# Low-rank keys from raw frames, 80 own frames, ten weight slots, and four groups of the up projection as split products with tokens in rows

### What is the reference?

```python
xn = rmsnorm(x, attn_pre_norm)                  # D = 1024, 512 prompt frames + 64 sample frames
h = xn @ w_in                                   # GLA q,k,v,low,r; DSA q,k,v; indexer q,k,w; two gates
log_a = log_sigmoid(g_low @ w_gla_gate_up + b) / 16
A = rmsnorm(gla(q, k, v, log_a)) * silu(g_r)
B = attention over the top-k keys by  sum_h w_h * relu(i_q_h . i_k)
y = (sigmoid(ga) * (A @ Wa) + sigmoid(gb) * (B @ Wb)) @ w_out
x = x + rmsnorm(y)
u = rmsnorm(x) @ w_up                           # 1024 x 5632
hc = conv_b + sum(conv_w[j] * u[t - 2 + j] for j in range(3))
x = x + rmsnorm((gelu(hc[:, :2816]) * hc[:, 2816:]) @ w_down)
```

### Which lines change?

Four parts. (1) `il` is a plain float32 product of the gained weights with the raw frames, taken as each quarter of the frames lands; the frames' remainders `xg_lo`, which overwrite the raw frames, are made after it has read them. The indexer's queries `iq` follow it, the second panel comes in two halves, the eight warming matmuls among the frames go, and the index dots follow the whole of `gk1`. (2) The core's frames are rounded up from 76 to 80 rows. (3) Three more slots, in room that other tiles have left. (4) Groups 2, 4, 6 and 8 of the up projection are split products with the tokens as rows (80 x 512), which ScalarE scales and copies, TensorE transposes back inside the next group, and ScalarE copies to `hbuf`. The `hi` and `lo` rows of such a group, four of each, are made one split group ahead.

```diff
-QN = -(-SEQ // (CORES - 1)) + HALO
+QN = -(-(-(-SEQ // (CORES - 1)) + HALO) // 16) * 16
-SLOTS = 7
+SLOTS = 10
+SPLIT = (2, 4, 6, 8)
...
@@ ScalarE
+            act.wait_ge(sem("x1_root"), 1)
+            nc.scalar.activation(x1_hi[:, :, :], x1t[:, :, :], ACT.Copy).then_inc(sem("x1_hi_made"), 1)
+            hi(f"up{SPLIT[0]}", 0, 2)
             for i in range(GROUPS):
+                if i in SPLIT:
+                    filled(act, f"ut{i}")
+                    nc.scalar.activation(ut[:, SPLIT.index(i) % 2, :], rows_of(f"ut{i}"), ACT.Copy, scale=x1_ms[:, 3:4]).then_inc(emptied(f"ut{i}"), 1)
                 if i >= 1:
                     gelu(i - 1)
                     u_hi_part(i - 1)
+                if i in SPLIT[:-1]:
+                    hi(f"up{i + 2}", 0, 4)
+                if i in SPLIT:
+                    filled(act, f"up{i}")
+                    act.wait_ge(sem("tail_saved"), 2 * (i - 1))
+                    nc.scalar.activation(hbuf[:, i % 2, :, HALO:], blocks(f"up{i}", w=QN), ACT.Copy).then_inc(emptied(f"up{i}"), 1)
                 act.wait_ge(sem("halo_set"), i + 1)
+                if i == GROUPS - 1:
+                    hi("down", *EARLY[i])
...
@@ VectorE
+            tt(il_gained[:, :]..., panels[0][:, 0:ROW * P]..., sm("gpre")..., ALU.mult).then_inc(sem("il_gained"), 1)
-            lo("il", 0, 1)
             for q in range(4):
                 dve.wait_ge(sem("sq_ready"), q + 1)
+                if q < 3:
+                    dve.wait_ge(sem("frames_read"), q + 1)
+                else:
+                    filled(dve, "il")
                 frames_lo(2 * q)
                 frames_lo(2 * q + 1)
...
+                if i in SPLIT:
+                    u_lo_part(i - 1)
+                if i in SPLIT[:-1]:
+                    lo(f"up{i + 2}", 0, 4)
+                if i < 2:
+                    lo(f"up{SPLIT[0]}", 2 * i, 2 * i + 2)
+                if i == GROUPS - 1:
+                    lo("down", *EARLY[i])
                 dve.wait_ge(sem("hc_ready"), i + 1)
...
-            lo("down", *EARLY[GROUPS - 1])
@@ TensorE
             open_bank("il")
-            pe.wait_ge(sem("hi_made"), 1)
-            lo_made(pe, ROW0["il"])
+            pe.wait_ge(sem("il_gained"), 1)
             for k in range(KD):
-                if k == KD - 2:
-                    project("iq", UNIT0["iq"], 2, queries, w=QN)
-                pe.wait_ge(sem("xg_hi_made"), k + 1)
-                pe.matmul(bank("il"), row_hi[...], xg_hi[:, k, N:], start=(k == 0), stop=False)
-                pe.matmul(bank("il"), panels_lo[0][...], xg_hi[:, k, N:], start=False, stop=False)
-                if k in (1, 3):
-                    warm("ssq", WARM_FRAMES)
-            for k in range(KD):
-                xg_lo_made(pe, k)
-                ins = pe.matmul(bank("il"), row_hi[...], xg_lo[:, k, N:], start=False, stop=(k == KD - 1))
+                pe.wait_ge(sem(f"xt{k // 2}_loaded"), 16)
+                ins = pe.matmul(bank("il"), il_gained[:, P * k:P * k + P], xg[:, k, N:], start=(k == 0), stop=(k == KD - 1))
...
-            keys_of("gk", 0, recurrent, between=frame_roots)
-            keys_of("gk", 1, recurrent, between=index_dots)
+            keys_of("gk", 0, recurrent)
+            frame_roots()
+            keys_of("gk", 1, recurrent, between=head_weights)
+            index_dots()
...
+            def token_major(i):
+                pe.wait_ge(sem("x1_lo_made"), 1)
+                open_bank(f"ut{i}")
+                for j in range(KD // 2):
+                    r = ROW0[f"up{i}"] + j
+                    slot, c = row_slot(r)
+                    pe.wait_ge(sem("hi_made"), r + 1)
+                    for k in (2 * j, 2 * j + 1):
+                        w = row_hi[:, r % HI_SLOTS, 512 * (k % 2):512 * (k % 2) + 512]
+                        pe.matmul(rows_of(f"ut{i}"), x1_hi[:, k, :], w, start=(k == 0), stop=False)
+                        pe.matmul(rows_of(f"ut{i}"), x1_lo[:, k, :], w, start=False, stop=False)
+                    lo_made(pe, r)
+                    for k in (2 * j, 2 * j + 1):
+                        w = panels_lo[slot][:, c.start + 512 * (k % 2):c.start + 512 * (k % 2) + 512]
+                        ins = pe.matmul(rows_of(f"ut{i}"), x1_hi[:, k, :], w, start=False, stop=(k == KD - 1))
+                    ...
+            def feature_major(i):
+                emptied_by(pe, f"ut{i}", 1)
+                open_bank(f"up{i}")
+                for c in range(4):
+                    ins = pe.transpose(blocks(f"up{i}", w=QN)[:, c, :], ut[:, SPLIT.index(i) % 2, P * c:P * c + P], sm("ident")[0:QN, 0:QN])
+                close_bank(f"up{i}", ins)
             for i in range(GROUPS):
-                project(f"up{i}", ...)
+                if i in SPLIT:
+                    token_major(i)
+                else:
+                    project(f"up{i}", ..., between=lambda: previous(i))     # after 3 of its 4 blocks
```

More of the change, by code:

```diff
@@ L54 @@
 ENDS = (HALO + DEC, QN)
-WARM_UP, WARM_AGAIN, WARM_FRAMES = 20, 6, 4
+WARM_UP, WARM_AGAIN = 20, 6
 KEEP_WARM = {"x1t0": 2}
@@ L67 @@
                ("gr", 8 * KD), ("ga", 8 * KD), ("gb", 8 * KD), ("gv", 8 * KD), ("wb", 8 * 4), ("wa", 8 * KD), ("out", 8 * KD),
-               ("up", 2 * KF * KD), ("down", KD * KF)]
+               *((f"up{i}", 4 * KD) for i in range(GROUPS)), ("down", KD * KF)]
 UNIT0 = {name: sum(c for _, c in UNIT_COUNTS[:i]) for i, (name, _) in enumerate(UNIT_COUNTS)}
@@ L72 @@
 PANELS = -(-UNITS // PANEL)
-SLOTS = 7
-FIRST_PANEL = dict(zip(range(SLOTS), (0, 1, 2, 3, UNIT0["wb"] // PANEL + 4, UNIT0["up"] // PANEL + 6, UNIT0["up"] // PANEL + 7)))
+SLOTS = 10
+FIRST_PANEL = dict(zip(range(SLOTS), (0, 1, 2, 3, UNIT0["wb"] // PANEL + 6, UNIT0["up0"] // PANEL + 8, UNIT0["up0"] // PANEL + 9,
+                                      UNIT0["gb"] // PANEL, UNIT0["gb"] // PANEL + 1, UNIT0["wb"] // PANEL + 7)))
 SLOT, PREVIOUS, NTH = [], [], []
@@ L87 @@
 ROW = 8
-SECTIONS = [(name, dict(UNIT_COUNTS)[name] // ROW) for name in ("il", "gk", "ak", "av", "ga", "gb", "gv", "wb", "wa", "out", "down")]
+SECTIONS = [(name, dict(UNIT_COUNTS)[name] // ROW) for name in ("gk", "ak", "av", "ga", "gb", "gv", "wb", "wa", "out", *(f"up{i}" for i in SPLIT), "down")]
 ROW0 = {name: sum(c for _, c in SECTIONS[:i]) for i, (name, _) in enumerate(SECTIONS)}
 ROW_UNIT = [UNIT0[name] + ROW * i for name, c in SECTIONS for i in range(c)]
-ROW_ENDS = {ROW0["gk"] + h: f"gk{h}" for h in range(GH)} | {ROW0[name]: name for name in ("il", "ak", "av")}
-ROW_ENDS |= {ROW0[name] + c - 1: name + "1" for name, c in SECTIONS if name not in ("il", "gk", "ak", "av")}
+ROW_ENDS = {ROW0["gk"] + h: f"gk{h}" for h in range(GH)} | {ROW0[name]: name for name in ("ak", "av")}
+ROW_ENDS |= {ROW0[f"up{i}"] + 3: f"ut{i}" for i in SPLIT}
+ROW_ENDS |= {ROW0[name] + c - 1: name + "1" for name, c in SECTIONS if name not in ("gk", "ak", "av") and not name.startswith("up")}
 HI_SLOTS = 6
@@ L119 @@
          ("x1t0", 2, 1), ("x1t1", 3, 1), ("x1t2", 0, 1), ("x1t3", 1, 1), ("x1_root", 0, 1)]
-FILLS += [(f"up{i}", (2, 3, 6, 7)[i % 4], 1) for i in range(GROUPS)]
+for i in range(GROUPS):
+    FILLS += [(f"ut{i}", 1, 1)] if i in SPLIT else []
+    FILLS += [(f"up{i}", (2, 3, 6, 7)[i % 4], 1)]
 FILLS += [("down0", 4, 1), ("down1", 5, 2)]
@@ L197, in build_program @@
         pt = at("pt", [P, 2, KT, 4, QN], r_t)
-        u_hi, u_lo = at("u_hi", [P, KF, QN], r_l, F32R), at("u_lo", [P, KF, QN], r_l + 4 * KF * N, F32R)
-        hc = at("hc", [P, 2, 4, QN], r_l + 8 * KF * N)
-        hbuf = at("hbuf", [P, 2, 4, HALO + QN], r_l + 8 * KF * N + 4 * D)
+        u_hi, u_lo = at("u_hi", [P, KF, QN], r_l, F32R), at("u_lo", [P, KF, QN], r_l + 4 * KF * QN, F32R)
+        hc = at("hc", [P, 2, 4, QN], r_l + 8 * KF * QN)
+        hbuf = at("hbuf", [P, 2, 4, HALO + QN], r_l + 8 * KF * QN + 32 * QN)
+        assert 8 * KF * QN + 32 * QN + 32 * (HALO + QN) <= 20 * D
         assert r_t == r_l + 4 * KD * SEQ and 8 * KF * N + 4 * D + 32 * (HALO + N) <= 8 * KD * SEQ
@@ L209, in build_program @@
         tails = at("tails", [P, 2 * KF, 2, HALO], r_z)
-        il = tile("il", [P, SEQ])
-        ak, av, v_rows = tile("ak", [P, SEQ]), tile("av", [P, SEQ]), tile("v_rows", [P, KT, P])
-        rs = tile("rs", [P, SEQ])
+        r_keys = room(4 * SEQ)
+        il, ak, av, rs = (at(name, [P, SEQ], r_keys + 4 * SEQ * i) for i, name in enumerate(("il", "ak", "av", "rs")))
+        v_rows = tile("v_rows", [P, KT, P])
         prefix = tile("prefix", [P, GSEQ])
@@ L224, in build_program @@
         aq, dsa_lo = at("aq_sb", [P, 4, QN], r_aq), at("dsa_lo", [P, 4, QN], r_aq, F32R)
-        gq, gk, k_inv = tile("gq_sb", [P, GH, QN]), tile("gk_sb", [P, GH, N]), tile("k_inv", [P, GH, N])
-        zo, bo = tile("zo", [P, GH, N]), tile("bo", [P, GH, N])
-        e_left = tile("e_left", [P, GH, N])
+        gq = tile("gq_sb", [P, GH, QN])
+        r_own = room(5 * GH * N)
```

(97 more changed lines are left out.)

28 lines of the change are left out of this document (20 added, 8 removed).

### What did one profiled run look like?

One profiled execution on the slowest core, in us unless ns is written; L12 is line 12 of the kernel. 1 busy time (PEld: TensorE's weight loads), 2 busy tenths in 40 slices (PEclk: granted clock), 3 DMA queues, 4 the chain that ended last, 5 costly groups with the idle time before them and its releaser, 6 DMA issues.

```text
span 336.1 us, 4881 instructions; the slowest of 8 cores (329.1 to 336.1 us)
## 1 busy us (share of the span) xinstructions
PE 318.1 (95%) x1893; PEld 246.4 (73%) x1893; DVE 220.7 (66%) x400; ACT 170.2 (51%) x293; POOL 16.1 (5%) x47
## 2 busy tenths in 40 slices
PE   8769999999999999999999989899999999999990
PEld 8658767789536676548886645599999999976660
DVE  1693489999917788567309998544454343679962
ACT  3681541463604974568149865335323224659931
POOL 1011300000100000000001000000000000120000
PEclk9996999999999999999999999999999999999996
DMA  6998573038997004999457979789999999999801
GB/s 125 293 332 236 189 253 126 0 128 258 313 302 252 0 2 159 310 315 318 165 191 259 289 255 329 260 266 309 307 336 331 349 349 348 352 288 314 300 0 37
DMA packets 13191, 80.21 MB, mean 239 GB/s; under 512 B 1708, under 2 KB 1876, under 8 KB 4464
## 3 DMA queue, kind: packets, MB, share of 16 engines
q1 hardware_dynamic: 11696, 74.88, 68.5%
q0 software_dynamic: 1328, 5.01, 4.7%
q10 hardware_dynamic: 144, 0.01, 0.0%
HBM read 78.31 MB, written 1.58 MB: 238 GB/s over the span
## 4 chain that ended last, share of the span: by engine, by line
PE 77%; DVE 7%; DMA 7%; ACT 3%; SPq 2%; issue 1%; DVEq 0%; ACTq 0%
PE ps L1054 29%; DMA slot<-weights 7%; PE ps L1105 5%; PE ps L1100 5%; PE ps L1101 5%; DVE slot_lo L678 5%; PE ps L1139 4%; PE ps L1079 4%; PE ps L1342 3%; PE ps L1067 3%; PE ps L1069 3%; PE ps L1348 3%; ACT row_hi L432 2%; SPq L327 1%; PE ps L1126 1%
## 5 line engine op out<-in xcount | busy, mean ns | idle before, releaser
L678 DVE TENSOR_TENSOR slot_lo<-slot,row_hi 128x1024 fp32r<-128x1024 f32 x73 | 85.9, 1220 | 12.6 <-ACT row_hi L432 12.5
L432 ACT ACTIVATE row_hi<-slot 128x1024 fp32r<-128x1024 f32 x72 | 72.6, 1051 | 23.7 <-DMA slot<-weights 21.6
L1054 PE MATMUL ps<-x1t,slot 128*128 128x76 f32 x704 | 79.0, 275 | 0.0
L1054 PEld LDWEIGHTS ps<-x1t,slot 128*128 128x128 f32 x704 | 78.8, 192 | 0.0
L647 ACT ACTIVATE hc<-hbuf,small_sb 128x76 f32<-128x76 f32 x44 | 16.2, 438 | 31.5 <-DVE hbuf L986 31.5
L1054 PE MATMUL ps<-xn,slot 128*128 128x76 f32 x160 | 20.1, 290 | 2.8 <-DMA slot<-weights 2.8
L1054 PEld LDWEIGHTS ps<-xn,slot 128*128 128x128 f32 x160 | 19.8, 206 | 3.3 <-DMA slot<-weights 3.2
L678 DVE TENSOR_TENSOR hbuf<-ps,root_row 128x304 f32<-128x304 f32 x11 | 5.2, 474 | 21.6 <-PE ps L1054 21.6
L1067 PE MATMUL ps<-xg_hi,row_hi 128*128 128x512 f32 x48 | 19.1, 399 | 0.0
L1069 PE MATMUL ps<-xg_lo,row_hi 128*128 128x512 f32 x48 | 19.0, 395 | 0.0
L996 DVE SCALAR_TENSOR_TENSOR hc<-hbuf,small_sb,hc 128x76 f32<-128x76 f32 x44 | 10.1, 293 | 12.1 <-ACT hc L647 12.1
(11 more groups left out here) (273 smaller groups left out, 541.2 us busy)
## 6 DMA issues: line engine op xcount, KB each, us to landing
slot<-weights SPq DMA_DIRECT2D x67, 1024.0 KB, 8.2
xg<-x_keys_t SPq DMA_DIRECT2D x4, 512.0 KB, 12.0
x_rows_sb<-x_rows POOLq DMA_DIRECT2D x1, 1536.0 KB, 9.2
slot<-weights SPq DMA_DIRECT2D x2, 512.0 KB, 10.1
small_sb<-small SPq DMA_DIRECT2D x1, 624.5 KB, 20.8
gains_sb<-gains POOLq DMA_DIRECT2D x2, 304.0 KB, 9.2
xo<-x_own_t SPq DMA_DIRECT2D x2, 256.0 KB, 4.3
s_in<-state POOLq DMA_DIRECT2D x1, 512.0 KB, 4.9
```

The lines of the kernel that those rows point to most:

```text
L432: nc.scalar.activation(row_hi[:, r % HI_SLOTS, :], panels[slot][:, c], ACT.Copy).then_inc(sem("hi_made"), 1)
L678: return nc.vector.tensor_tensor(out, a, b, op)
L1054: ins = pe.matmul(ps[:, BANK[name], w * c:w * c + w], unit(un), x(i), start=(i == 0), stop=(i == k - 1))
```

### How fast was the old version?

| | before |
|---|---|
| median of 3 runs | 338.83 us |
| the profiled execution | 338.24 us |
| its span, slowest core (core 2) | 336.1 us |
| spans of the cores | 329.1 to 336.1 us |
| PE busy | 318.1 us (95%) |
| PEld busy | 246.4 us (73%) |
| DVE busy | 220.7 us (66%) |
| ACT busy | 170.2 us (51%) |
| weights and inputs read | 78.31 MB |

### Faster or slower?

Faster: a run takes 2.5% less time than it did.

The changed kernel takes 330.34 us (median of 4 runs, 329.67 to 331.17) against 338.57 us for the kernel before on the same chip: a ratio of 0.9746 (95% interval 0.9705 to 0.9787), 8.2 us faster. The profiled execution took 331.17 us with a span of 329.1 us, and its cores lie between 325.0 and 329.1 us.

The account below looks back on a forecast made before the run. TensorE was taken to bound the kernel nearly everywhere (95% busy), with VectorE level near the down projection's end. Start, slots and rows summed to 338.8 - 4.5 - 0.5 + 0.3 = 334.1 us; predicted 334.0 us, range 329.0 to 338.5 us.

Parts of the forecast that it names:

- The up and down projections would cancel: Both projections: four split groups give back about 5 us, lost again in the down projection; zero together, within 2 us.
- 8 us minus its slack of a few us: Up projection: VectorE falls about 8 us behind over three pairs of groups, less its slack, ahead of the down projection's remainders.
- The premise that VectorE's remainders already set the end of the down projection: Down projection's end: 20 remainders take 23.0 us of the last 31 us without idle time, so VectorE is level with TensorE.
- 4.8 us of the 5.3 us: Up projection's serial round: 5.3 us more, from one hi of 1.05 us and four lo of 1.2 us, less hbuf's 0.5.
- The start would give 6 us, of which 4.5 reach the end: Start: about 6 us gained in all; DMA arrivals and VectorE's busy stretch through the top-k let some 4.5 us through.
- 1.8 us of the wait: Start: the wait of 2.83 us for the second panel shrinks to about 1 us.
- 4 us of pieces moved ahead: Start: il pieces left behind iq, about 4 us, move ahead of it into the time in which frames land.
- 2 us of clock: Start, at iq: 2 us more if the half clock stays away (3.70 us where 1.96 us is the full price).
- 80 rows would cost 0.3 us: Frames of a core rounded up to 80 rows: a cost of about 0.3 us.
- The slots would save 0.5 us: Added weight slots: they may save 0.5 us of waits.
- the predicted 4.8: Whole kernel: the gain in us from 338.8 us to the forecast 334.0 us.

### Why was the prediction right in direction and too small in size?

**Where the 8.2 us come from.** There is no single cause; three parts of the change carry it. The reordered start is worth 3.2 us: with the start of before in the changed kernel the time rose from 336.0 to 339.19 us. The rounding from 76 to 80 rows is worth 2.2 us: alone in the kernel before, it gave a ratio of 0.9937 (0.9896 to 0.9978), while the medians, 343.38 against 346.18 us, lie 2.8 us apart. The three added slots are worth 1.55 us where they were isolated, on a chip with a lower clock and with the up projection plain (338.25 against 336.7 us), and part of that comes with a still lower clock in the down projection; in the runs in which the change was timed, the stretch in which they first open is 2.5 us shorter, but there all parts of the change are together. The split groups, the largest piece of code, gave 0.7 us (336.7 us with all groups plain against 336.0 us, within the spread of the runs). In sum that is 7.7 us; the kernel before took 344.0 us beside the changed one's 336.0 us, which is 8.0 us by the medians and about 7.2 us by the ratio of 0.9789. The rows were measured on another chip, and these prices hold for the order in which the parts were taken out.

**The up and down projections would cancel: right in the sum, wrong in a premise.** The prediction put a split group at about 6 us of TensorE against 7.2 us and the gain at 5 us, and had all of it lost again in the down projection because VectorE and ScalarE need a longer round. The up projection became 4.5 us shorter (78.8 to 74.3 us, 6.0 us a split group) and the down projection 4.5 us longer (31.3 to 35.8 us). With all groups plain the two took 111.4 us in sum, against 110.4 us with the split groups. VectorE's last scaling of an up group, which before started 0.2 us after the first matmul of the down projection, now lagged it by 3.6 us, within the "8 us minus its slack of a few us" that the prediction gave loosely.

The premise that VectorE's remainders already set the end of the down projection is wrong: before, TensorE ran through it without a wait, for all that VectorE was never idle. The time is lost at its beginning, in two waits of 1.9 and 1.8 us within its first 12.5 us. And 1.2 us of the 4.5 us are not the split groups' at all, as the down projection took 32.5 us with all groups plain and the rest of the change in place; what brings them stays open. So that the sum came out at zero is in part luck. The prediction also made VectorE's remainders 4.8 us of the 5.3 us that it added to the round of both engines. With these made light, at unchanged work of ScalarE and TensorE, the lag halved to 1.8 us and the down projection took 34.0 us instead of 35.8 on the cores at the full clock: the remainders are about half of it. ScalarE's rows, which stand behind its last gelu, still held TensorE for 1.8 us; that they are the other half is read from this wait and not shown by a run of its own. A size was off too: 24 matmuls at eight in 2.12 us are 6.4 us before any transpose, and the 6.0 us measured come from matmuls 0.23 us apart.

**The start would give 6 us, of which 4.5 reach the end: right in kind, too large.** The terms, 1.8 us of the wait, 4 us of pieces moved ahead and 2 us of clock, add up to 7.8 us and not to 6. On the core that they were read from the key scales came 7.3 us earlier (46.3 to 39.1 us), and 5.7 us earlier on the median core. The wait for the second panel went (2.83 us to none), and the half clock at `iq` too (32 records in 3.69 us). But in the runs of the change 2.9 us of it were lost in the very next stretch, where the prediction saw no loss: the third head's keys now wait for two short DMAs that bring the mask rows (3.11 us on the slowest core), and the granted clock then is the lower one for some 5 us. With the old start put back the difference at the end was 3.2 us. There the key scales came 4.5 us later, the next stretch gave back only 0.6 us and the one with the top-k and the second gate's weights, where the prediction had put the loss, 1.2 us. So the loss was put in one of two places.

**80 rows would cost 0.3 us: wrong in sign, and the first step that failed.** The prediction counted only 5% more columns and left the transfers out. The last store of `y`, which nothing overlaps, is 2.2 us shorter. With 76 rows the busy share of the 16 DMA engines is 0.1 to 0.3, mostly 0.2, with 80 rows 0.6 to 0.9. By the Trainium skill (DMA: Bandwidth & Descriptors, on why a DMA increments its semaphore by 16), a transfer is split over the largest number of engines up to 16 that divides its slowest dimension. That is 4 for 76 rows and 16 for 80, and the trace agrees in its busy shares.

**The slots would save 0.5 us: right in sign, too small.** It is a third of the 1.55 us isolated and a fifth of the 2.5 us by which the stretch got shorter. The prediction counted waits only, and the view of waits shows 0.3 us for ScalarE's rows in the middle. The timeline shows rows of the second gate at 1.6 to 1.85 us each instead of 1.39, and the chain of waits has a DMA piece of 8.92 us there. Seven rows took 12.3 us where their full pace is 9.7 us, and this stretch is 2.5 us shorter with the change. Isolated at the lower clock, the slots gave 0.9 us there (106.8 against 105.9 us); the rest of the 1.55 us lies in the down projection, at a granted clock of 1.00 with ten slots and 0.92 with seven on core 6, and no run shows whether the slots brought it.

The two misses, 2.5 us for the rows and 1 to 2 us for the slots, point the same way. With the 0.7 us of the split groups, and less the start's 1.3 us too much, they come to 2.9 to 3.9 us, where the predicted 4.8 and the measured 8.2 us differ by 3.4.

### What carries over to other kernels?

Choose a tile's row count for its DMAs too: a last store that nothing hides is paid in full, and 76 instead of 80 rows cost 2.2 us here. When work is moved off the busiest engine, add up the serial round of the engines that feed it up to the end of the last stage: the 4.5 us that TensorE saved in one projection were met by 4.5 us more in the next, some 3.3 us of them by this round. Starved rows can hide between matmuls without showing as a wait, so compare the distance of like instructions in the timeline with their full pace.

### What did the runs show of the hardware?

- A larger store can be the faster one by its number of partitions: 304 KB in 76 rows moved at 33 to 115 GB/s, 320 KB in 80 rows at 190 to 300 GB/s.
- A TensorE pause of 3.11 us was followed by some 5 us at the lower clock level, with 512-column matmuls 0.43 us apart instead of 0.23, so that the pause cost 2.4 us more than its own length (the stretch took 32.1 us, where 26.6 us is its length without both). The Trainium skill (TensorE: Matmul & The Clock Gate, on the clock gate) has the array fall from 2.4 to 1.2 GHz when it idles and rise again when busy; the trace agrees with both levels. On core 2, where the same wait was 1.2 us, the matmuls behind it stayed 0.23 us apart and the stretch took 27.9 us.
- The kernel before took 338.6, 344.0 and 346.2 us in three sets of runs, with a granted clock of 0.98 to 1.00 in the first and 0.92 to 0.98 in the others. The lower clock didn't fall on all stretches alike: in the plain up projection, of short matmuls, it was 1.00 and the stretch took 78.8 us in every trace, while from the queries to the attention values it was 0.91 to 0.97 on the second and third chip, against 1.00 before. In the down projection 512-column matmuls were 0.23 us apart at a granted clock of 1.00 and 0.26 us at 0.81.
